# Chunked delta rule: the triangular inverse kept in 64 columns, its transpose made by transposing the updated T

### What is the reference?

```python
def chunk_gated_delta(q, k, v, g, beta, s0):
    c = GDN_CHUNK if t >= GDN_CHUNK else t          # 64
    ...
    decay = jnp.exp(jnp.where(incl, gc[..., :, None] - gc[..., None, :], -jnp.inf))
    k_beta = kb * bb[..., None]
    lmat = jnp.where(strict, jnp.einsum('nbhid,nbhjd->nbhij', k_beta, kb) * decay, 0.0)
    rhs = jnp.concatenate([vb * bb[..., None], k_beta * jnp.exp(gc)[..., None]], axis=-1)
    sol = lax.linalg.triangular_solve(lmat + jnp.eye(c, dtype=F32), rhs, left_side=True,
                                      lower=True, unit_diagonal=True)
    u, w = sol[..., :dv], sol[..., dv:]
    ...
```

### What does the change do?

`Tc` keeps each tile's two 64x64 diagonal blocks side by side in the rows: 64 columns for a tile in the operand of `below`, written twice so that the tile stays 128 wide. The products `below` and `change` take 64 columns instead of 128. `change_turned` is gone for levels 0 to 3: the updated T is turned on TensorE (`back`), and the two diagonal quarters of each tile are copied to TT by ScalarE (rows 0 to 63) and VectorE (rows 64 to 127). At level 4 the old form is kept, and its subtraction is split in two. The first turn of TT becomes a product with `fold`, two 64x64 identities one above the other. `head_invert` moves to the end of a level: two pieces at levels 0 and 1, one at levels 2 and 3.

```diff
--- before.py
+++ after.py
@@ -237,6 +237,7 @@
         masks_turned, masks_ready = sem("masks_turned"), sem("masks_ready")
         l_ready, lv_ready, bt_done, tm_ready = sem("l_ready"), sem("lv_ready"), sem("bt_done"), sem("tm_ready")
         lt_done, b_ready, tb_done, inv_ready = sem("lt_done"), sem("b_ready"), sem("tb_done"), sem("inv_ready")
+        inv_top, fold_ready = sem("inv_top"), sem("fold_ready")
         w_done, u_done, w_ready = sem("w_done"), sem("u_done"), sem("w_ready")
         sv_done, vs_ready, vs_turned, vns_ready = sem("sv_done"), sem("vs_ready"), sem("vs_turned"), sem("vns_ready")
         vx_ready, sdec_ready, sx_done, ss_ready = sem("vx_ready"), sem("sdec_ready"), sem("sx_done"), sem("ss_ready")
@@ -350,9 +351,11 @@
         dc = place(8)
         rqb, rkb, gcb = ([raw[2 + x][:, NT * i:NT * (i + 1)] for x in range(2)] for i in range(3))
         beb = [a[:, :] for a in tmp]
-        Tm = [bx[x][:, 0:TW] for x in range(2)]
+        Tc = [bx[x][:, 0:TW] for x in range(2)]
         VX = bx
         Bm, vp = kb, qh
+        Bc = [kb[x][:, 0:3 * CHUNK] for x in range(2)]
+        fold = Gf[:, 2 * NT + 4 * P:2 * NT + 4 * P + CHUNK]
         dec, QT, eg = fsil, [a[:, 0:NT] for a in ftap], tmb
         deci = [a[:, 3:3 + NT] for a in fpad]
         ndif = [Gf[:, 0:NT], Gf[:, NT:2 * NT]]
@@ -376,6 +379,18 @@
 
         def tile3(ap):
             return ap.rearrange("p (n t) -> p n t", n=3)
+
+        def half(ap, n, i):
+
+            return ap[CHUNK * i:CHUNK * (i + 1), 0:n * P].rearrange("p (n t) -> p n t", n=n)[:, :, CHUNK * i:CHUNK * (i + 1)]
+
+        def twice(ap, n):
+
+            return ap[:, 0:n * CHUNK].rearrange("p (n d t) -> p n d t", n=n, d=1).to_broadcast([P, n, 2, CHUNK])
+
+        def pairs(ap, n):
+
+            return ap[:, 0:n * P].rearrange("p (n d t) -> p n d t", n=n, d=2)
 
         def bcast(ap, n, w):
 
@@ -1191,6 +1206,9 @@
                     def T(ap, c, w=P):
                         return ap[:, c * P:c * P + w]
 
+                    def C(ap, c):
+                        return ap[:, c * CHUNK:(c + 1) * CHUNK]
+
                     for x in range(2):
                         h, (ba, bb, bc, bd) = b * 2 + x, bank[4 * x:4 * x + 4]
                         if not isinstance(b, int):
@@ -1214,7 +1232,12 @@
                         turn(bd, vf[x]).then_inc(kv_turned, 1)
                     for x in range(2):
                         pe.wait_ge(tt_ready, b * 2 + (x + 1))
-                        turn(bank[4 * x], TT[x]).then_inc(t_turned, 1)
+                        if isinstance(b, int):
+                            pe.wait_ge(fold_ready, 1)
+                        for c in T3:
+                            ins = nc.tensor.matmul(C(bank[4 * x], c), T(TT[x], c), fold, start=True, stop=True)
+                        ins.then_inc(t_turned, 1)
+
                     def below(lev, x):
 
                         if lev == 0:
@@ -1223,8 +1246,13 @@
                             pe.wait_ge(tm_ready, b * 8 + (2 * (lev - 1) + x + 1))
                         pe.wait_ge(lv_ready, b * 10 + (2 * lev + x + 1))
                         for c in range(3 if lev < 2 else 2):
-                            ins = nc.tensor.matmul(T(bank[4 * x], c), T(LV[x][lev], c), T(Tm[x], c), start=True, stop=True)
+                            ins = nc.tensor.matmul(C(bank[4 * x], c), T(LV[x][lev], c), T(Tc[x], c, CHUNK), start=True, stop=True)
                         ins.then_inc(lt_done, 1)
+
+                    def inverse_read(lev, x):
+
+                        pe.wait_ge(inv_ready, b * 10 + (2 * (lev - 1) + x + 1))
+                        pe.wait_ge(inv_top, b * 8 + (2 * (lev - 1) + x + 1))
 
                     def change(lev, x):
 
@@ -1232,33 +1260,37 @@
                         if lev == 0:
                             pe.wait_ge(vp_ready, b * 2 + (x + 1))
                         else:
-                            pe.wait_ge(inv_ready, b * 10 + (2 * (lev - 1) + x + 1))
+                            inverse_read(lev, x)
                         for c in range(3 if lev < 2 else 2):
-                            ins = nc.tensor.matmul(T(bank[4 * x + 3], c), T(TT[x], c), T(Bm[x], c), start=True, stop=True)
+                            ins = nc.tensor.matmul(C(bank[4 * x + 3], c), T(TT[x], c), C(Bc[x], c), start=True, stop=True)
                         ins.then_inc(bt_done, 1)
 
-                    def change_turned(lev, x):
+                    def back(lev, x):
 
                         if lev == 0:
                             pe.wait_ge(kv_scaled, b * 2 + (x + 1))
-                        if lev == 4:
-                            pe.wait_ge(b_ready, b * 10 + (2 * lev + x + 1))
-                            pe.wait_ge(inv_ready, b * 10 + (2 * (lev - 1) + x + 1))
                         for c in range(3 if lev < 2 else 2):
+                            ins = nc.tensor.transpose(T(bank[4 * x + 2], c), T(Tc[x], c), ident[:, :])
+                        ins.then_inc(tb_done, 1)
+
+                    def last_change_turned(x):
+
+                        pe.wait_ge(b_ready, b * 10 + (8 + x + 1))
+                        inverse_read(4, x)
+                        for c in range(2):
                             ins = nc.tensor.matmul(T(bank[4 * x + 2], c), T(Bm[x], c), T(TT[x], c), start=True, stop=True)
                         ins.then_inc(tb_done, 1)
 
                     for lev in range(5):
-                        below(lev, 0)
-                        if lev > 0:
-                            change_turned(lev - 1, 1)
-                        below(lev, 1)
-                        if lev < 4:
-                            change(lev, 0)
-                        change_turned(lev, 0)
-                        if lev < 4:
-                            change(lev, 1)
-                    change_turned(4, 1)
+                        for x in range(2):
+                            below(lev, x)
+                            if lev > 0:
+                                back(lev - 1, x)
+                        for x in range(2):
+                            if lev < 4:
+                                change(lev, x)
+                            else:
+                                last_change_turned(x)
                     for x in range(2):
                         ba, bb, bc, bd = bank[4 * x:4 * x + 4]
                         pe.wait_ge(inv_ready, b * 10 + (9 + x))
@@ -1792,12 +1824,19 @@
                         ins.then_inc(vp_ready, 1)
                     for x in range(2):
                         act.wait_ge(t_turned, b * 2 + (x + 1))
-                        nc.scalar.activation(Tm[x], bank[4 * x][:, 0:TW], ACT.Copy).then_inc(t_ready, 1)
+                        nc.scalar.activation(pairs(Tc[x], 3), twice(bank[4 * x], 3), ACT.Copy).then_inc(t_ready, 1)
                     for lev in range(5):
-                        w = (3 if lev < 2 else 2) * P
+                        w = (3 if lev < 2 else 2) * CHUNK
+                        n = 3 if lev < 3 else 2
                         for x in range(2):
                             act.wait_ge(lt_done, b * 10 + (2 * lev + x + 1))
-                            nc.scalar.activation(Bm[x][:, 0:w], bank[4 * x][:, 0:w], ACT.Copy).then_inc(b_ready, 1)
+                            if lev < 4:
+                                nc.scalar.activation(Bc[x][:, 0:w], bank[4 * x][:, 0:w], ACT.Copy).then_inc(b_ready, 1)
+                            else:
+                                nc.scalar.activation(pairs(Bm[x], 2), twice(bank[4 * x], 2), ACT.Copy).then_inc(b_ready, 1)
+                            if lev > 0:
+                                act.wait_ge(tb_done, b * 10 + (2 * (lev - 1) + x + 1))
+                                nc.scalar.activation(half(TT[x], n, 0), half(bank[4 * x + 2], n, 0), ACT.Copy).then_inc(inv_top, 1)
                     for x in range(2):
                         act.wait_ge(w_done, b * 2 + (x + 1))
                         nc.scalar.activation(WQ[x][:, NT:2 * NT], bank[4 * x][:, 0:NT], ACT.Copy, scale=-1.0)\
@@ -2335,6 +2374,7 @@
                     vec.tensor_tensor(hbuf[x][:, :], hbuf[x][:, :], sq[x][:, 0:NT], ALU.mult).then_inc(h_mid, 1)
 
                 S.wait()
+                vec.tensor_tensor(fold, ident[:, 0:CHUNK], ident[:, CHUNK:P], ALU.add).then_inc(fold_ready, 1)
                 keys(0, 0)
                 keys(0, 1)
                 queries(0)
@@ -2366,19 +2406,26 @@
                             else:
                                 S.mark(ins)
                     for lev in range(5):
-                        w = (3 if lev < 2 else 2) * P
+                        k = 3 if lev < 2 else 2
+                        n = 3 if lev < 3 else 2
+                        for x in range(2):
+                            if lev > 0:
+                                dve.wait_ge(tb_done, b * 10 + (2 * (lev - 1) + x + 1))
```

(19 more changed lines are left out.)

### What does the profiler show before the change?

The page is one execution under the profiler, slowest core; times in us unless marked ns, Lnnn a source line. Parts: engine busy times, 40 slices in busy tenths (PEclk is TensorE's granted clock), DMA queues, the critical chain, the costliest instruction groups (busy, mean ns, idle before and its releaser), DMA issues.

```text
span 1568.3 us, 32552 instructions
## 1 busy us (share of the span) xinstructions
PE 1520.0 (97%) x10354; PEld 1481.2 (94%) x10354; DVE 803.9 (51%) x1787; ACT 735.4 (47%) x1406; POOL 1087.2 (69%) x1044
## 2 busy tenths in 40 slices
PE   5999999999999999999999999999899999999998
PEld 5999999998999999888999999999788889999997
DVE  4455555116545412997645521666667776554401
ACT  5655443345444435556544434557534424444332
POOL 5657878774877678985776767766645656767674
PEclk9999999999999999999999999999999999999998
DMA  5434445453444655222556455544412125444453
GB/s 196 148 113 153 144 159 162 136 137 106 154 154 147 164 149 175 83 80 73 163 163 167 135 139 145 186 131 143 128 39 83 60 92 172 159 151 145 125 151 109
DMA packets 87678, 212.48 MB, mean 135 GB/s; under 512 B 25424, under 2 KB 33136, under 8 KB 87472
## 3 DMA queue, kind: packets, MB, share of 16 engines
q1 hardware_dynamic: 87600, 211.49, 44.0%
HBM read 201.80 MB, written 9.66 MB: 135 GB/s over the span
## 4 chain that ended last, share of the span: by engine, by line
PE 91%; DVE 5%; issue 2%; ACT 1%; DMA 1%; POOL 1%; DVEq 0%; SPq 0%; POOLq 0%; ACTq 0%
PE bank L871 26%; PE bank L873 26%; PE bank L872 26%; PE bank L1226 2%; PE bank L1087 2%; PE bank L1248 1%; PE bank L1237 1%; DVE ssq L1875 1%; PE bank L1286 1%; PE bank L1140 1%; POOL M L701 0%; DVE bank L2149 0%; DMA raw<-in_a_in 0%; PE bank L1316 0%; DMA fst<-in_d_st 0%
## 5 line engine op out<-in xcount | busy, mean ns | idle before, releaser
L595 POOL TENSOR_TENSOR wlo<-raw,whi 128x512 fp32r<-128x512 f32 (+3 forms) x400 | 460.6, 1151 | 381.6 <-ACT whi L1379 344.3
L871 PE MATMUL bank<-Gh,whi 128*128 128x320 f32 x1928 | 603.1, 313 | 19.7 <-DVE Gl L1864 15.8
L873 PE MATMUL bank<-Gh,wlo 128*128 128x320 f32 x1928 | 596.6, 309 | 0.0
L872 PE MATMUL bank<-Gl,whi 128*128 128x320 f32 x1928 | 596.4, 309 | 0.0
L597 POOL TENSOR_TENSOR wlo<-raw,whi 128x512 fp32r<-128x512 f32 (+2 forms) x400 | 481.3, 1203 | 0.0
L1379 ACT ACTIVATE whi<-raw 128x1024 fp32r<-128x1024 f32 (+3 forms) x400 | 374.9, 954 | 49.2 <-PE bank L873 38.6
L871 PEld LDWEIGHTS bank<-Gh,whi 128*128 128x128 f32 x1928 | 362.6, 188 | 23.9 <-issue 15.3
L872 PEld LDWEIGHTS bank<-Gl,whi 128*128 128x128 f32 x1928 | 362.9, 188 | 1.1
L873 PEld LDWEIGHTS bank<-Gh,wlo 128*128 128x128 f32 x1928 | 362.6, 188 | 0.0
L871 PE MATMUL bank<-Hh,whi 128*128 128x320 f32 x912 | 283.6, 311 | 4.0 <-DVE Hl L2090 2.5
L873 PE MATMUL bank<-Hh,wlo 128*128 128x320 f32 x912 | 281.8, 309 | 0.0
(11 more groups left out here) (372 smaller groups left out, 1814.9 us busy)
## 6 DMA issues: line engine op xcount, KB each, us to landing
raw<-in_f_up SPq DMA_DIRECT2D x176, 512.0 KB, 3.4
raw<-in_f_down SPq DMA_DIRECT2D x64, 384.0 KB, 3.2
raw<-in_f_down SPq DMA_DIRECT2D x64, 320.0 KB, 3.2
raw<-in_c_pw SPq DMA_DIRECT2D x24, 512.0 KB, 3.6
raw<-in_a_in SPq DMA_DIRECT2D x16, 512.0 KB, 3.6
raw<-in_d_qk SPq DMA_DIRECT2D x16, 512.0 KB, 3.7
raw<-in_d_vg SPq DMA_DIRECT2D x16, 512.0 KB, 3.6
raw<-in_a_out SPq DMA_DIRECT2D x8, 512.0 KB, 3.5
```

Of the source, the lines that this page charges most:

```text
L595: pool.tensor_tensor(wlo[k][:, 0:half], raw[k][:, 0:half], whi[k][:, 0:half].bitcast(F32), ALU.subtract).then_inc(half_ready, 1)
L871: nc.tensor.matmul(dst, wh, h, start=start and n == 0, stop=False)
L872: nc.tensor.matmul(dst, wh, lo, start=False, stop=False)
L873: ins = nc.tensor.matmul(dst, wl, h, start=False, stop=stop and end and n == len(tiles) - 1)
```

### What were the times without the change?

| | |
|---|---|
| median of 3 runs | 1571.55 us (1569.86 to 1572.32) |
| span of the profiled execution | 1568.3 us |
| TensorE (PE) busy | 1520.0 us, 97% |
| TensorE weight load (PEld) busy | 1481.2 us, 94% |
| VectorE (DVE) busy | 803.9 us, 51% |
| ScalarE (ACT) busy | 735.4 us, 47% |
| GpSimd (POOL) busy | 1087.2 us, 69% |
| the part that the change touches | 1130 to 1276 us of the span |

### What did the forecast say?

The prediction took TensorE, paced by weight loads, to bound the inverses. Added dependencies, about 1.0 us for each of pairs 1 to 3 and 0.4 for pair 0, made 3.4, less slack 3 us: 1574.5 us, range 1570.3 to 1577.8.

### Did it help?

Change in run time: +1.5%.

The changed kernel takes 1591.86 us (median of 4, 1590.80 to 1601.08) against 1571.93 us (median of 4, 1569.86 to 1572.94): a ratio of 1.0148, 95% interval 1.0126 to 1.0170 (the quotient of the two medians is 1.0127). It is 20 us slower. The profiled executions have spans of 1590.5 and 1568.3 us.

The account below looks back on a forecast made before the run.

Parts of the forecast that it names:

- the price of TensorE's own work: In each pair's inverse, weight loads set the pitch, so 64 columns gain nothing beyond about 0.05 us at a block's end.
- The rival named in the prediction: In the inverses, 44 narrow products a pair save 2.2 us, ending near 1566 us; faster by over 0.2% given 0.14.
- The count of instructions: In the inverse, 34 products for each head before and after, two instructions each, so the number of instructions is kept.
- The stalls: In pairs 1 to 3, VectorE's reciprocals and a product delay the next copies: 0.1 us at level 1, 0.5 at level 2.
- 1.0 us was forecast: Sum of added dependency costs per inverse: about 1.0 us more for each of pairs 1 to 3, 0.4 for pair 0.

### Why was the prediction wrong?

The prediction said 1574.5 us, 3 us slower; the kernel is 20 us slower. The direction was right, the size wrong by a factor of nearly seven, and the cause is one that the prediction did not consider: TensorE's clock.

**Main cause.** In the changed kernel three of the four inverses (the stretch in which a pair of heads gets its inverse T) run almost wholly at 1.2 GHz, at mean clocks of 0.53 to 0.55. They take 22.5 to 23.4 us where the one at 2.4 GHz takes 16.3 us, and the sum over the four is 85.4 us against 65.9 us before: 19.5 us of the 22.2 us between the two profiled spans. The medians of the timed runs differ by 19.9 us. The change halves the columns of two kinds of product, LV times T (`below`) and the one that is subtracted from T (`change`). The runs put the loss down to these columns. With both narrow products put back to 128 columns and everything else as changed, the kernel took 1574.7 us; with only the first of them (LV times T) put back, 1571.4 us. And the old kernel with nothing changed but that these two products compute only the first 64 columns of each tile took 1608.8 us, with the clock at 0.51 to 0.54 in three of its four inverses.

**TensorE was busy in those stretches.** In the third pair of the changed kernel it is busy 22.46 of 22.54 us at a mean clock of 0.55. The Trainium skill, page "TensorE: Matmul & The Clock Gate", Part 1, says that the gate gives the lower clock to an idle array and the full one to a busy one. If busy means the busy share in the profile, this case does not agree; that share stays at 99%, and the clock goes with the columns. The share counts each matmul to an end that the profile models, so it does not tell how many columns went through. Nor did idle time cost an inverse its clock: the one that kept it had the lowest share, 14.80 of 16.31 us. The trace of before held a hint of it: in the third pair the clock was full through the inverse and fell behind sixteen products of 16 columns (L1286), although these stood back to back. It fell there in the first and the third pair, and not in the other two. In the timeline of before the instructions that follow them take up to 1.7 times as long as the same ones ahead of them:

```profile
1240.29 0.44 PE L1316 MATMUL bank<-Hl_spare,Hh_spare 128*128 128x128 f32 x2
...
1240.73 1.91 PE L1286 MATMUL bank<-Hl_spare,M 128*128 128x16 f32 x16
...
1245.49 0.72 PE L1316 MATMUL bank<-Hl_spare,Hh_spare 128*128 128x128 f32 x2
```

The granted clock of that stretch shows the same:

```profile
1243.00:1246.00 3.00, 3.00 (x16) 0.50 0.00 0
```

**The step that failed** is the price of TensorE's own work. The prediction said "The load sets the pitch, so I count no gain in TensorE time", added no loss either, and so carried the prices read at full clock over to the changed kernel. The granted clock has no term in the sum; it was put at nothing without a reason. The observation itself held and was measured: the old kernel with 64 columns takes 15.80 us for an inverse at full clock, as with 128, and its blocks of six weight loads start 0.67 us apart with either width. The same page of the Trainium skill, section "LDWEIGHTS (loading the stationary operand)", has the load's time set by the number of columns of the weights. These loads agree: their weights have 128 columns in every block, and the pitch is 0.11 us each. What failed is the conclusion that a column that saves nothing also costs nothing to leave out: in place of no change in TensorE's time, leaving the columns out lowered the clock in three of four inverses and cost 19.5 us.

**The rival named in the prediction** (64-column products run 0.05 us shorter each, 1566 us) would have saved 2.2 us a pair. In the old order of products 64 columns saved nothing (the same 15.80 us). In the new order, at full clock, they saved 0.33 us an inverse (16.31 us in place of 16.64 us with all columns), a seventh of what the rival needed.

**The count of instructions** was also wrong. The prediction had two instructions for every product after as before. A turn of T by a transpose takes one: the page has 10,298 matmuls in place of 10,354, which is 80 fewer in the turns and 24 more in the product with the folded identity. With the turn made as a product instead, an inverse at full clock took 17.45 us in place of 16.31 us. So the forecast left out a gain of about 1.1 us a pair, which hides part of what the stalls cost: the 1.1 us and the 0.5 us by which the inverse is still longer than before come to an estimated 1.6 us.

**The stalls** were forecast from reciprocals of VectorE that stand ahead of the copies to TT, 0.1 us at level 1 and 0.5 us at level 2. They are real and stand where the prediction put them, but small beside the clock. At full clock the changed inverse takes 16.31 us, 0.5 us more than before, where 1.0 us was forecast. The largest gap is ahead of `change` at level 2 in the second pair. The timeline of the changed kernel shows VectorE busy with two reciprocals and the QT product until 1192.85 us, the two copies of a quarter of each tile to TT behind them, and TensorE idle for 0.74 us (forecast: 0.5 us):

```profile
1191.35 1.16 DVE L2368 RECIPROCAL sq<-sq 128x80 f32<-128x80 f32 x2
...
1192.42 0.43 DVE L2434 TENSOR_TENSOR ftap<-bank,fpad 128x320 f32<-128x320 f32 x1
...
1192.88 0.63 DVE L2414 COPY Hl_spare<-bank 64x192 f32<-64x192 f32 x2
...
1193.35 0.63 PE L1265 MATMUL bank<-Hh_spare,Hl_spare 128*128 128x64 f32 x4 [0.74 <-ACT Hh_spare L1834]
```

The row names ScalarE's copy L1834 as what TensorE waited for, but that copy ended at 1192.59 us; the first of VectorE's copies is what came last. With the reciprocals cut to one column each (on the changed kernel with all products at 128 columns), an inverse took 15.26 us in place of 16.64 us. So they cost 1.4 us a pair there, over twice the 0.6 us forecast.

**The range** of 1570.3 to 1577.8 us holds the two kernels with the new order that kept the clock: 1571.4 us with one of the two kinds of product at 128 columns, 1574.7 us with both. That the second comes so near the forecast of 1574.5 us is in part luck: the sum had left out the saved instructions and had the reciprocals too cheap. No run has all products of the change at 64 columns and the full clock in every pair.

**What stays open.** Why the second pair kept the full clock, both in the changed kernel and in the old one with 64 columns, was not tried. Nor was the first kind of product (LV times T) at 64 columns with the second at 128, so it is open whether the sum of the columns counts or the kind of product. The turns by single-instruction transposes may add to the fall: as products with the identity they gave mean clocks of 0.76 and 0.83 in the first two pairs, but the kernel still took 1595.7 us.

### What carries over to other kernels?

Where the weight loads set TensorE's pitch, narrower products save next to nothing (here 0 to 0.33 us of 16 us), and they can cost half the clock although the profile shows the engine 99% busy; keep the wide operand, above all if the extra columns are free copies of the same data. Before forecasting a change that streams fewer columns, read the granted clock by stage and look for places where narrow products already made it fall. A short piece of another engine's side work (here a reciprocal of 0.63 us) must be placed anew when its engine gets onto the critical path.

### What did the hardware show that was not expected?

- TensorE at 99% to 100% busy stayed at 1.2 GHz through a whole inverse. In the old kernel with 64 columns in two products of three, stretches of 28.8, 27.8 and 27.5 us had mean clocks of 0.51, 0.54 and 0.54.
- Making up about half of the columns was enough: with 64 columns in `change` alone the clock stayed at 1.00 in pairs 1 to 3.
- The first inverse of the old kernel, at the lower clock near its start, had the full one back by 1138 us with 128 columns in all products, and did not get it back in 28.78 us (mean clock 0.51) with 64 in two of three.
- A transpose of an f32 tile is one instruction (0.11 us in the chain for one tile), a product of f32 tiles two (0.22 us).
- Stretches that no edit touched also differ in clock from profile to profile: from 340 to 400 us it was 1.00 in the profile of before and 0.97 in that of after. This may be part of the 4.0 us by which the changed kernel is late at the first inverse; the old kernel with 64 columns, the same up to there, came 5.0 us late.
